# Recurrent stage rebuilt: its preparation dealt out over the projection's chunks, the triangular inverse on 64x64 blocks, a state chain of two products, the norm with tokens on partitions

## What was changed

The columns of the input projection are reordered, so that the low-rank columns and k come first and the attention's q, k and v last. After each chunk's evacuation a function `beside(c)` issues a piece of the preparation on all three engines. The attention's helpers are split so that its four units can be issued by hand, with the triangle products for L and L^T between them; the transposes of the scaled keys follow it. All triangle matrices are kept as 64x64 blocks, two chunks stacked on the partitions (rows 0 to 63 and 64 to 127), so that one 128x128 matrix becomes two products of 64x64x64 that lie on different rows and columns of TensorE, and an elementwise pass over a matrix has half as many elements per partition. The other three triangle products are issued between the levels of the inverse. The inverse is applied to values (W) and keys (Q) once for all chunks; a chunk's state then needs one product with the state before it, two additions and a scaling, and the outputs come from products beside that chain. The group norm is done with tokens on partitions, with reductions on VectorE, and the result is transposed.

```diff
-    hy = np.concatenate([hy[:, 0:512], twice(hy[:, 512:640], 2), hy[:, 768:2560], hy[:, 640:768]], 1)
+    hy = np.concatenate([hy[:, 2304:2560], hy[:, 1280:1792], hy[:, 768:1280], hy[:, 1792:2304], hy[:, 0:512],
+                         twice(hy[:, 512:640], 2), hy[:, 640:768]], 1)
...
+            def beside(c):
+                if c == 2:
+                    wps, aps = (banks(2 * n, 2).rearrange("p (c t) -> p c t", c=4) for n in range(2))
+                    at["wps"], at["aps"] = wps, aps
+
+                    @block.tensor
+                    def _(_e):
+                        E.wait_ge(*at["lora_in"])
+                        for n in range(4):
+                            cs = slice(n * P, (n + 1) * P)
+                            E.matmul(wps[:, n, :], prm("wa2")[0:64, cs], wa[0:64, :], start=True, stop=True)
+                            ins = E.matmul(aps[:, n, :], prm("wa2")[64:128, cs], wa[64:128, :], start=True, stop=True)
+                        at["lora"] = pe.count(ins.then_inc(pe.sem, 1))
+                if c in (3, 4):
+                    @block.scalar
+                    def _(_e):
+                        A.wait_ge(*at["lora"])
+                        for n in (2 * c - 6, 2 * c - 5):
+                            at["sig"] = act.count(A.activation(ld[:, n, :], at["wps"][:, n, :], ACT.Sigmoid,
+                                                               bias=prm("w0")[:, n:n + 1]).then_inc(act.sem, 1))
...
+                if c == 15:
+                    @block.vector
+                    def _(_e):
+                        at["a"] = dve.count(V.scalar_tensor_tensor(a_, kk_, -1.0, a_, ALU.mult, ALU.mult).then_inc(dve.sem, 1))
+
...
+                if c == 17:
+                    @block.vector
+                    def _(_e):
+                        V.wait_ge(*at["e_inv"])
+                        V.wait_ge(*at["a"])
+                        V.tensor_tensor(kk_, kk_, t1_, ALU.mult)
...
             def evac(c, b, p):
+                if c < 14:
+                    m = 12 + c if c < 2 else c + 2 if c < 6 else c - 6 if c < 10 else c - 2
+                    dst = ([r_] * 4 + [k_] * 4 + [v_] * 4)[m][:, (m % 4) * T:(m % 4 + 1) * T] if m < 12 else (wa, glo)[m - 12]
...
+                beside(c)
...
+            def gram(lhs, rhs, first):
+
+                done = []
+                for o in range(2):
+                    for n in range(8):
+                        for hb in range(2):
+                            tok = slice(n // 4 * P + hb * HD, n // 4 * P + (hb + 1) * HD)
+                            ins = E.matmul(bank(first + o)[two[hb], n * HD:(n + 1) * HD], lhs[two[o], n % 4, tok],
+                                           rhs[two[o], n % 4, tok], start=True, stop=True)
+                    done.append(pe.count(ins.then_inc(pe.sem, 1)))
+                return done
+
...
+            def blocks(out, o, lhs, rhs):
+
+                for n in range(8):
+                    for hb in range(2):
+                        ins = E.matmul(out[two[hb], n * HD:(n + 1) * HD], lhs[two[hb], 8 * o + n, :], rhs[two[hb], 8 * o + n, :],
+                                       start=True, stop=True)
+                return pe.count(ins.then_inc(pe.sem, 1))
...
+            scores(0, units[0])
+            scores(1, units[1])
+            exponentials(0, units[0])
+            scores(2, units[2])
+            exponentials(1, units[1])
...
+                at["L"] = gram(kap, bet, 2)
...
+            for src, dst in ((kap, kapt), (bet, bt), (kh, kt)):
+                for t in range(NT):
+                    b = 4 + n % 4
+                    n += 1
+
+                    @block.tensor
+                    def _(_e):
+                        E.wait_ge(*at["kr"])
+                        for point in bank_free[b]:
+                            E.wait_ge(*point)
+                        for c in range(4):
+                            ins = E.transpose(bank(b)[:, c * P:(c + 1) * P], src[:, c, t * P:(t + 1) * P], ident)
+                        Ring.p = pe.count(ins.then_inc(pe.sem, 1))
+
...
+            extra = {1: (kh, kap, "upper", MT, "MT"), 2: (bet, rh, "upper_in", A1, "A1"), 3: (kh, rh, "upper_in", A2, "A2")}
+                t_pts, upd = [], []
+                for o in range(2):
                     @block.tensor
                     def _(_e):
+                        E.wait_ge(*lm_pts[o])
+                        E.wait_ge(*x_ready[o])
+                        for point in bank_free[o]:
+                            E.wait_ge(*point)
+                        lm_read[o] = blocks(bank(o), o, LM, X)
 
                     @block.scalar
                     def _(_e):
+                        A.wait_ge(*lm_read[o])
+                        if l > 1:
+                            A.wait_ge(*xt_ready[o])
+                        bank_free[o] = [act.count(A.activation(T2[:, half[o], :], pairs(bank(o)), ACT.Copy).then_inc(act.sem, 1))]
+                        t_pts.append(bank_free[o][0])
                 if l == 1:
                     @block.scalar
                     def _(_e):
                         A.wait_ge(crow_in, 16)
                         al(A.activation(crow[:, :], crow[:, :], ACT.Silu).then_inc(act.sem, 1))
+                for o in range(2):
+                    if l + 1 < LEVELS:
+                        level_mask(l + 1, o)
+                for o in range(2):
+                    @block.tensor
+                    def _(_e):
+                        E.wait_ge(*t_pts[o])
+                        E.wait_ge(*xt_ready[o])
+                        if l + 1 < LEVELS:
+                            for point in bank_free[4 + o]:
+                                E.wait_ge(*point)
+                            at["up_x"] = blocks(bank(4 + o), o, XT, T2)
+                        for point in bank_free[2 + o]:
+                            E.wait_ge(*point)
+                        at["up_xt"] = blocks(bank(2 + o), o, T2, XT)
+
+                    @block.vector
+                    def _(_e):
+                        if l + 1 < LEVELS:
+                            V.wait_ge(*at["up_x"])
+                            x_ready[o] = dve.count(V.tensor_tensor(X[:, half[o], :], X[:, half[o], :], pairs(bank(4 + o)),
+                                                                   ALU.add).then_inc(dve.sem, 1))
+                            bank_free[4 + o] = [x_ready[o]]
+                        V.wait_ge(*at["up_xt"])
+                        xt_ready[o] = dve.count(V.tensor_tensor(XT[:, half[o], :], XT[:, half[o], :], pairs(bank(2 + o)),
+                                                                ALU.add).then_inc(dve.sem, 1))
+                        bank_free[2 + o] = [xt_ready[o]]
...
+            def state_sum(q4):
+
+                t, hb, _tok = tokens_of(q4)
+                for h_ in range(8):
+                    c, o, hc = h_ // 2, h_ % 2, slice(h_ * HD, (h_ + 1) * HD)
+                    E.matmul(H[q4][two[o], c, :], kt[two[hb], t, hc], vt[two[hb], t, hc], start=True, stop=False)
+                    ins = E.matmul(H[q4][two[o], c, :], bt[two[hb], t, hc], W[two[hb], t, hc], start=False, stop=True)
+                return pe.count(ins.then_inc(pe.sem, 1))
+
+            def through_q(q4, dst, rhs):
+
+                t, hb, _tok = tokens_of(q4)
+                for h_ in range(8):
+                    ins = E.matmul(dst[q4][two[h_ % 2], h_ // 2, :], Q[two[hb], t, h_ * HD:(h_ + 1) * HD], rhs(t, hb, h_),
+                                   start=True, stop=True)
+                return pe.count(ins.then_inc(pe.sem, 1))
...
+            for n in range(1, 4):
+                t, hb, tok = tokens_of(n)
 
                 @block.tensor
                 def _(_e):
+                    E.wait_ge(*at["S", n - 1])
+                    if n < 3:
+                        E.wait_ge(*at["gt", n])
+                        for c in range(4):
+                            for o in range(2):
+                                ins = E.matmul(quarter(4, n - 1)[two[o], c, :], GT[n][two[o], c, :], ST[n - 1][two[o], c, :],
+                                               start=True, stop=True)
+                        at["move"] = pe.count(ins.then_inc(pe.sem, 1))
+                    if n == 1:
+                        at["own", 0] = own_output(0)
+                        at["own", 1] = own_output(1)
+                    else:
+                        if n == 2:
+                            E.wait_ge(*at["r", 3])
+                            E.wait_ge(*at["gt", 1])
+                            todo = (1, 2)
+                        else:
+                            todo = (3,)
+                        for q4 in todo:
+                            qt, qb, _tok = tokens_of(q4)
+                            for c in range(4):
+                                for o in range(2):
+                                    ins = E.matmul(bank(((5, 7), (3, 6))[qt][o])[two[qb], c * HD:(c + 1) * HD],
```

(231 more changed lines are left out.)

586 lines of the change are left out of this document (304 added, 282 removed).

## The computation

```python
def rwkv7_time_mix(z, mu, w0, w2, a0, a2, g2, k_k, k_a, r_k, ln_g, ln_b):
    z = z + (z_prev - z) * mu
    r, k, v, w_lo, a_lo, g_lo = split_cols(z, RWKV_SPLITS)
    log_w = -jax.nn.softplus(-(w0 + jnp.tanh(w_lo) @ w2)) - 0.5
    decay = jnp.exp(-jnp.exp(log_w))
    a = jax.nn.sigmoid(a0 + a_lo @ a2)
    g = jax.nn.sigmoid(g_lo) @ g2
    ...
    kk = k * k_k; kk = kk / max(norm(kk), 1e-12)
    k = k * (1 + (a - 1) * k_a)
    def step(S, inp):           # one of 256 tokens, S is 64x64 for each head
        sa = einsum('bhij,bhj->bhi', S, kk_t)
        S = S * w_t - sa * (kk_t * a_t) + v_t * k_t
        return S, einsum('bhij,bhj->bhi', S, r_t)
    ...
    y = group_norm(y) * ln_g + ln_b
    return (y + sum(r * k * r_k) * v) * g

def hybrid_swa_rwkv(h, ...):
    z = h @ w_in
    o = concatenate([swa_sink_attention(q, k, v, ...), rwkv7_time_mix(z[..., 768:], ...)])
    return o @ w_out
```

## The kernel as it stood

| | us |
|---|---|
| median of 3 runs (lowest, highest) | 2390.08 (2387.15, 2391.14) |
| the profiled execution's own time | 2388.49 |
| its span, first to last instruction | 2386.7 |
| PE busy, share of the span | 2074.2 (87%) |
| VectorE (DVE) busy | 1576.3 (66%) |
| ScalarE (ACT) busy | 1156.4 (48%) |
| mean granted TensorE clock, 1 being 2.4 GHz | 0.915 |

### One profiled run, no edit

The page is one execution under the profiler, slowest core; times in us unless marked ns, Lnnn a source line. Parts: engine busy times, 40 slices in busy tenths (PEclk is TensorE's granted clock), DMA queues, the critical chain, the costliest instruction groups (busy, mean ns, idle before and its releaser), DMA issues.

```text
span 2386.7 us, 35354 instructions
## 1 busy us (share of the span) xinstructions
PE 2074.2 (87%) x14130; PEld 1855.4 (78%) x14130; DVE 1576.3 (66%) x2487; ACT 1156.4 (48%) x1993; POOL 0.2 (0%) x4
## 2 busy tenths in 40 slices
PE   7729769998887899999999978499999998678998
PEld 7619659998865699889989855279998998267998
DVE  4467377775256677787767879668778773376555
ACT  4322046565245565666655633256566563355332
POOL 0000000000000000000000000000000000000000
PEclk9769679999878899999999989789999999779999
DMA  8200037635220476668844310048877882303552
GB/s 307 70 0 1 1 142 255 229 142 195 88 97 1 154 251 233 219 239 290 292 143 158 141 54 1 1 176 293 283 261 265 282 289 80 130 1 129 190 185 71
DMA packets 96531, 378.29 MB, mean 159 GB/s; under 512 B 5744, under 2 KB 5872, under 8 KB 95600
## 3 DMA queue, kind: packets, MB, share of 16 engines
q1 hardware_dynamic: 96368, 376.03, 44.8%
HBM read 374.96 MB, written 1.05 MB: 158 GB/s over the span
## 4 chain that ended last, share of the span: by engine, by line
PE 75%; DVE 19%; ACT 3%; issue 2%; DMA 0%; DVEq 0%; SPq 0%; ACTq 0%
PE psum L902 30%; PE psum L918 14%; PE psum L652 7%; PE psum L709 5%; DVE htok L1876 2%; PE psum L1149 2%; PE psum L646 2%; DVE buf L565 2%; PE psum L885 2%; PE psum L2295 1%; PE psum L1505 1%; PE psum L494 1%; PE psum L1749 1%; DVE buf L2075 1%; PE psum L1122 1%
## 5 line engine op out<-in xcount | busy, mean ns | idle before, releaser
L902 PEld LDWEIGHTS psum<-buf,buf 128*128 128x128 f32 x6048 | 741.9, 192 | 9.3
L902 PE MATMUL psum<-buf,buf 128*128 128x256 f32 x6048 | 745.7, 283 | 0.0
L918 PE MATMUL psum<-buf,buf 128*128 128x512 f32 x1584 | 383.6, 391 | 2.2 <-DVE buf L967 2.2
L918 PEld LDWEIGHTS psum<-buf,buf 128*128 128x128 f32 x1584 | 289.3, 188 | 57.8 <-DVE buf L967 3.0
L800 DVE TENSOR_TENSOR buf<-ring,buf 128x1024 fp32r<-128x1024 f32 x264 | 311.0, 1219 | 9.6 <-DVE modT L856 7.5
L794 ACT ACTIVATE buf<-ring 128x1024 fp32r<-128x1024 f32 x264 | 263.0, 1045 | 0.0
L652 PE MATMUL psum<-buf,buf 128*128 128x256 f32 x2064 | 255.0, 284 | 9.2 <-DVE buf L565 9.1
L652 PEld LDWEIGHTS psum<-buf,buf 128*128 128x128 f32 x2064 | 249.3, 192 | 14.6 <-DVE buf L565 14.6
L565 DVE TENSOR_TENSOR buf<-ring,buf 128x1024 fp32r<-128x1024 f32 x132 | 161.2, 1224 | 126.5 <-ACT buf L559 117.6
L816 DVE TENSOR_TENSOR buf<-ring,buf 128x1024 fp32r<-128x1024 f32 x132 | 161.7, 1225 | 86.4 <-ACT buf L811 86.4
L811 ACT ACTIVATE buf<-ring 128x1024 fp32r<-128x1024 f32 x132 | 139.4, 1056 | 87.7 <-PE psum L918 85.1
(11 more groups left out here) (317 smaller groups left out, 2279.8 us busy)
## 6 DMA issues: line engine op xcount, KB each, us to landing
ring<-in_w_ffn SPq DMA_DIRECT2D x88, 1536.0 KB, 6.7
buf<-in_w_mod SPq DMA_DIRECT2D x144, 512.0 KB, 4.6
ring<-in_w_conv SPq DMA_DIRECT2D x44, 1536.0 KB, 6.6
ring<-in_w_ssd_in SPq DMA_DIRECT2D x16, 1536.0 KB, 6.5
ring<-in_w_ns_in SPq DMA_DIRECT2D x9, 1536.0 KB, 6.5
ring<-in_w_hy_in SPq DMA_DIRECT2D x7, 1536.0 KB, 19.7
ring<-in_w_ssd_out SPq DMA_DIRECT2D x5, 1536.0 KB, 7.0
ring<-in_w_cmp SPq DMA_DIRECT2D x4, 1024.0 KB, 4.8
```

The source lines that it names most:

```text
L902: ins = E.matmul(b[:, g * T:(g + 1) * T], w[:, wa, g, k, :], h[:, ha, k, :], start=k + n_ == 0, stop=k == KC - 1 and n_ == 2)
L918: ins = E.matmul(acc[:, t, g * 512:(g + 1) * 512], hr[z][:, ha, t * P:(t + 1) * P], wd[z][:, wa, g * 512:(g + 1) * 512], start=j == 0 and ...
```

## Expected

From 108 to 310 us a chain of waits through all engines was taken to set the time. Preparation 49, inverse -4, chain 10 and norm 13 sum to 68 us less; 78 was taken: 2312 us, range 2278 to 2338.

## Timing with the edit

Change in run time: -5.5%.

| | before | after |
|---|---|---|
| median (lowest, highest), us | 2389.27 (2387.15, 2391.14) | 2258.11 (2257.51, 2259.93) |
| span of the profiled execution, us | 2386.7 | 2255.9 |
| mean granted TensorE clock | 0.915 | 0.937 |

The ratio is 0.9453, 95% interval 0.9442 to 0.9464: the kernel is 131 us faster. The predicted time was 2312 us, the range 2278 to 2338.

What follows compares the result with a forecast made beforehand.

Steps and rivals of the forecast that it cites:

- up to 100 us less if the clock stayed high in the inverse: Whole kernel: up to 100 us saved instead of the summed 68 if TensorE's clock stayed high in the inverse.
- The projection pays about 12 us for the preparation, VectorE and ScalarE have room: Projection: 26.62 us VectorE and 16.07 us ScalarE work fit in; full TensorE's part adds about 12 us.
- 74 us between attention and inverse become 13, 49 us less net: Attention's end to inverse's start: 13 us of passes and transposes remain of 74; net 49 us less.
- The inverse runs at a low clock, 12 to 15 us a level, 65 us for all: Inverse with triangle products: low clock expected, about 65 us, 13 more; 9 us of triangle products elsewhere go, together 4 less.
- Products on two halves overlap, 0.14 us each: Small stacked products: alternating halves overlap, about 0.14 against 0.24 us each, at about half clock.
- Chunk products 33 us, 10 less: Chain of chunk products, 43 us: about 200 small products take 30 us with waits, plus 3 for W and Q.
- Norm 11 us, 13 less: Norm, 24 us: one slow wide reciprocal and two cold head sums go, about 11 us left.
- If the halves didn't overlap, the kernel would take 2405 us: Strongest way to slower: 0.24 us a product, inverse 130 us, chain 60; slower at all had chance 0.04.

## Review

### Why the prediction was right in direction and too small in size

The measured change is -131 us; 78 us less was forecast, from a sum of 68, and up to 100 us less if the clock stayed high in the inverse. The cause of the outcome: the stretch from the projection's last evacuation to the output projection's first weight split shrank from 227.7 to 89.5 us (-138.3), against 10.2 us more in the projection; all that follows took 2.7 us less, which no run here explains. Of the 138.3 us, 72.3 went with the attention and the preparation, 24.8 with the inverse, 29.5 with the chunk products and 11.7 with the norm. The sum was 63 us short, and the main cause is TensorE's clock: 1.00 throughout the inverse and the chunk products, where about half was expected. With a high clock in the inverse alone the forecast was 100 us less; the other 31 us lie nearly all in the chunk products and the preparation.

- *The projection pays about 12 us for the preparation, VectorE and ScalarE have room.* Right: 10.2 us, TensorE busy 62.00 of 62.00 us. With the preparation moved back behind the projection, and nothing else changed, the kernel took 24.1 us more.
- *74 us between attention and inverse become 13, 49 us less net.* Too small by 13 us: the gap is 2.8 us, and attention and preparation together with the projection's growth are 62.1 us less. About 22 us of these are the place: with the preparation moved back behind the projection, the output projection began 21.5 us later. The other 40 are the work. Standing alone, the new preparation takes 32.0 us where the old one took 52 (108 to 160 us), with VectorE busy 14.92 us instead of 26.62; one reciprocal over 1024 columns had taken 6.56 us of it. The transposes and the passes over masks and diagonals took 22 us before (160 to 182 us). Now VectorE makes these passes beside the attention's last unit and the 24 transposes, which took 2.8 us. How much of the 20 us between 52 and 32.0 is the cheaper instructions and how much the higher clock (0.73 instead of 0.53), no run separates.
- *The inverse runs at a low clock, 12 to 15 us a level, 65 us for all.* This is the step that failed, with 29 of the 63 us. A level's products take 5.5 to 6.0 us, 7.3 to 7.9 us with a triangle product, all of it 36.2 us, because the granted clock is 1.00 throughout. The forecast was read from a stretch of the kernel before that had small products, TensorE busy 34.92 of 43 us and a clock of 0.62 (the chunk loop alone, 252 to 286 us: busy 85%, clock 0.52). Small products by themselves don't bring the clock down, as the inverse shows. With unused small products put in the old loop's waits (pauses of up to 0.40 us were left between its products) and 16 full products ahead of it, the clock was 1.00 in the same loop; with the full products alone it fell in the first chunk; with the fills and 20 small products ahead of them it stayed at 0.50 though TensorE never paused. The inverse had the high start and few waits: it began at 1.00, and TensorE was busy 34.02 of 35.90 us. That start was not a given. The attention ahead of it had lost the clock in a wait of 5.41 us, ran at 0.50 from 100 to 105 us and was back at 1.00 at 106 us, just ahead of the first triangle products (106.4 us). Whether the inverse would have stayed at 0.50 after a low start, as the filled loop did, no run shows.
- *Products on two halves overlap, 0.14 us each.* The mechanism was right, the size belongs to the low clock: 0.059 us at 1.00. With the products issued eight on one half and then eight on the other, a product took 0.096 us and the kernel 20.8 us more.
- *Chunk products 33 us, 10 less.* Too large by 19.5 us: 13.3 us, 29.5 less. They are the same kind of small products back to back: TensorE is busy 9.30 of 9.30 us at 1.00 from 160 to 169.3 us. Most of the miss is the clock again: by an estimate from the two prices, the forecast's 200 products are 16 us less at 0.059 than at 0.14 us each. Against the kernel before the clock is the smaller part: the old loop at 1.00, with unused products in its waits, still took 26.5 us of the 34.0, so the clock is worth about 7.5 us there. The rest goes with the new order of products, which no run took apart.
- *Norm 11 us, 13 less.* Close: 12.8 us, 11.7 less.
- *If the halves didn't overlap, the kernel would take 2405 us.* The sum is off: 130 us for the inverse with its triangle products instead of 61, 60 for the chain instead of 43, 49 less for the preparation and 13 less for the norm give 2414 us. The case didn't arise: with eight products in a row on one half the kernel took 2278.86 us.

The Trainium skill, in "TensorE: Matmul & The Clock Gate", Part 1, tells that the array's default is the throttled state and that activity releases it to full rate. The two levels are those seen here. The trace agrees for the 16 full products ahead of the old loop, during which the clock rose to 1.00; it doesn't for small products that kept TensorE busy all the time from 252 to 290 us in the filled loop, where the clock stayed at 0.50, and the measurement decides.

### What to carry to other kernels

A clock read from one stretch holds for another only if what ran ahead of it and its pauses are alike: look at what TensorE did before the clock fell, not at the size of the products alone. Work that hides under a TensorE-bound stretch is worth its place, but here the shorter form of the same preparation was worth about as much (20 us beside 24). Two 64x64 products of one matrix belong next to each other on different halves, and the order in which they are issued is worth 0.096 against 0.059 us a product.

### What the runs showed of the hardware

The granted clock held the level at which dense small products began: 1.00 through 54.7 us of 64x64 products, issued eight in a row on one half, that began at 1.00, and 0.50 through a loop with the same kind of products and no pause that began at 0.50. It rose during 16 products of 128x128x128 just ahead of the old chunk loop, in both kernels that had them. It had not risen during the products with 64 columns on 128x128 weights, and with 128 columns on 128x64 weights, that filled TensorE from 246 to 250 us in the same two runs. With those 16 ahead of it and nothing in its waits, the old loop lost its clock behind a pause of 0.78 us:

```profile
258.75 1.14 PE L1601 MATMUL psum<-buf,buf 64*64 64x64 f32 x16 [0.27 <-DVE buf L1592]
260.67 0.34 PE L1617 MATMUL psum<-buf,htok 64*64 64x64 f32 x4 [0.78 <-DVE buf L1608]
...
261.45 0.51 PE L1618 MATMUL psum<-htok,buf 64*64 64x64 f32 x4
```

(0.34 us for four records before the fall, 0.51 us behind it). Yet the attention of the changed kernel, with transposes, triangle products and value products between its waits, kept 1.00 through pauses of 0.77 and 1.17 us:

```profile
110.13 0.66 PE L1125 MATMUL psum<-early,buf 128*128 128x128 f32 x4 [0.77 <-DVE buf L1110]
...
115.78 1.14 PE L1152 MATMUL psum<-buf,htok 128*64 128x128 f32 x16 [1.17 <-ACT buf L1135]
```

The clock had come back in that attention only a little earlier, under transposes, score and value products with TensorE busy most of the time:

```profile
102.00:104.00 2.00, 2.00 (x12) 1.18 (x12) 1.60 (x7) 1.27 (x6) 0.00 (x0) 0.50 0.00 0
104.00:106.00 2.00, 1.81 (x14) 1.41 (x11) 1.70 (x4) 0.77 (x5) 0.00 (x0) 0.54 0.00 0
106.00:108.00 2.00, 2.00 (x66) 1.83 (x64) 1.93 (x4) 1.08 (x2) 0.00 (x0) 1.00 0.03 8
```

The inverse of the changed kernel, too, kept 1.00 through pauses of 0.89 and 1.10 us at its end. Which mix of products and pauses lets the clock fall or rise stays open.

The two halves of a stacked matrix are products on different rows and columns of the array that write different partitions of one bank of PSUM, the memory that TensorE writes to. As neighbours they took 0.059 us each, and with eight in a row on one half 0.096 us, so neighbours on different halves overlap. The Trainium skill, "TensorEngine Tiling (Array Packing)", Key Properties, states that different tiles can load weights and multiply in parallel. The trace agrees by these two numbers; which part of two products overlapped, it does not show. The Trainium skill, "TensorEngine Tiling (Array Packing)", Gotcha 1: PSUM Pressure, has different row tiles unable to access one PSUM bank at the same time. The pairs measured here lie on different row tiles and write one bank, and still took 0.059 us a product; whether both wrote at the same moment no run shows.
